# Second attention on TensorE: score and turn steps issued two heads at a time instead of one

## Chip, cores and metric

One NeuronCore of a Trainium2 chip runs the whole program. The metric is the device time of one execution in microseconds, the median of three runs. TensorE multiplies, VectorE and ScalarE move results out of PSUM and do the softmax, GpSimd makes the low halves of weights, and SyncE issues the loads.

## Reference, cut to what matters

Two transformer blocks on 512 tokens of width 1024. The second block holds two attentions of eight heads of width 64, a forgetting attention and a sparse one. Per head and block of 128 queries:

```python
s = einsum('bqhd,bkhd->bhqk', qb, k) * scale + bias      # forget sums, or T5 bias
s = where(allowed, s, -inf)                              # causal, or the top 128 keys
p = softmax(s)                                           # (128 queries x keys)
o = einsum('bhqk,bkhd->bqhd', p, v)
```

The q and k of each pair of heads come from `h @ w_in`, and the gates behind the attention from further columns of the same product. Everything is computed in float32 accuracy: a product is three passes, high x high, high x low and low x high.

## The kernel before, in words

The attention stage runs `p` over `2 * NQ` = 8 passes; a pass holds two heads (one for each half of the 128 partitions), the first four passes are the forgetting attention, the last four the sparse one. In a pass, `n` runs over 8 steps: query block `i = n // 2` (128 queries, `i + 1` blocks of keys) and head `hh = n % 2`. A head's work on one query block goes round the engines:

- `s_step(p, n)` on TensorE: two products for the scores (L981, L982) and one bfloat16 product that adds the mask (L987 causal, L985 selection). It waits until the scores two steps earlier in the same PSUM bank were read.
- `logits` on VectorE (L2380) reads the scores, adds the table and takes the maximum; `exps` on ScalarE (L1579); `weights` on VectorE (L2386, L2389) divides both heads' rows.
- `t_step(p, n)` on TensorE (L995): `i + 1` transposes ("turns") of 128x128 into one PSUM bank for each head, `TURNS = (TR, 3)`. It waits for the divided rows and for the copy that emptied its bank after the head's turns before: `wait(pe, sem(f"probt_ready{hh}"), NT * p + i)`.
- the copy of the turned rows to SBUF: for the even head `turned_even` on VectorE (L2395) and, for the last query block, `turned_last` on ScalarE (L1585); for the odd head always `turned_odd` on ScalarE (L1592).
- `pv(p, i)` on TensorE (L1008): the products with the values, both heads, on halves of the array (128 rows by 64 columns).

Scores run `LOOK = 4` steps ahead of the turns. Between these short pieces TensorE works through `pieces`: a piece is six products of 512 columns (two chunks of 1024 by three passes, L589 in `unit`); four pieces make a `unit`, the q of a later pass (slot 0) or its k (slot 1), later the gates. A unit opens with waits for `lo_ready` (the low halves that GpSimd makes, L550) and `bank_free`.

The order on ScalarE and VectorE is written out by hand too. ScalarE's end of a pass, which matters here:

```python
                turned_last(p)
                if p + 2 < 2 * NQ:
                    q_hi(p + 2, False)
                ...
                coming_exp(p, 6)
                if p + 2 < 2 * NQ:
                    q_hi(p + 2, True)
                turned_odd(p, 3)
                coming_exp(p, 7)
```

Each `q_hi` is two copies of 64x512 (L1565, L1566, then L1568, L1569). ScalarE's start of a pass is `coming_exp(p, 0)`, `turned_odd(p, 0)`, `coming_exp(p, 1)`, `y_evac(p - 1)` (waits for the last `pv` of the pass before), `k_hi(p + 1)`. On VectorE each step is: for even `n`, `weights` of the next query block and `turned_even`; then `logits` four steps ahead; then a `rounds` part of the selection (n = 1, 4, 5, 6 of the first four passes) or a `final_norm` (L2287, n = 2, 4, 5 from pass 5 on); at n = 3 `k_lows` and `y_lows`, at n = 7 `q_lows`.

Of the kernel before, what the change touches and what calls it, by code (L numbers as in the profile page):

```python
# [144 lines left out]
def wait(eng, sem, n):  # L145

    if not isinstance(n, int) or n > 0:
        eng.wait_ge(sem, n)
# [23 lines left out]
def build(nc, tab, x, norm1_g, w_in, conv_w, conv_norm_g, ret_norm_g, w_out, norm2_g, w_up, w_down,  # L172
# [30 lines left out]
    with ctx:  # L203
# [8 lines left out]
        def sem(name):  # L212
            if name not in sems:
                sems[name] = ctx.enter_context(nc.semaphore(name))
            return sems[name]
# [118 lines left out]
        def prob(n):  # L334

            return (prob_evens, prob_odds)[n // 2 % 2][:, n % 2, 0:(n // 2 + 1) * P]
# [238 lines left out]
        def _(pe):  # L575
# [396 lines left out]
            def s_step(p, n):  # L972
                i, hh = n // 2, n % 2
                if n == 0:
                    pe.wait_ge(sem("q_ready"), 2 * p + 3)
                    pe.wait_ge(sem("k_ready"), 2 * p + 2)
                wait(pe, sem("att_logit"), 8 * p + n - 1)
                keys = (i + 1) * P
                bank, at = SA + hh, 2 * (p % 2) + hh
                q = slice(i * P, (i + 1) * P)  # L980
                pe.matmul(ps[:, bank, 0:keys], q_up[:, at, q], k_both[:, at, 0:keys], start=True, stop=False)  # L981
                pe.matmul(ps[:, bank, 0:keys], q_dn[:, at, q], k_both[:, at, 0:keys], start=False, stop=False)  # L982
                if p >= NQ:
                    pe.wait_ge(sem("sel_ready"), i + 1)
                    last = pe.matmul(ps[:, bank, 0:keys], identb[:], sel[:, i, 0:keys], start=False, stop=True)  # L985
                else:
                    last = pe.matmul(ps[:, bank, keys - P:keys], identb[:], causalb[:], start=False, stop=True)  # L987
                last.then_inc(sem("att_s"), 1)

            def t_step(p, n):  # L990
                i, hh = n // 2, n % 2
                pe.wait_ge(sem("att_prob"), 8 * p + n + 1)
                wait(pe, sem(f"probt_ready{hh}"), NT * p + i)
                for j in range(i + 1):
                    last = pe.transpose(ps[:, TURNS[hh], j * P:(j + 1) * P], prob(n)[:, j * P:(j + 1) * P], ident)  # L995
                last.then_inc(sem("att_t"), 1)

            def pv(p, i):

                pe.wait_ge(sem("probt_ready0"), NT * p + i + 1)  # L1000
                pe.wait_ge(sem("probt_ready1"), NT * p + i + 1)
                if i == 0:
                    wait(pe, sem("att_y"), p)
                for j in range(i + 1):
                    for hh in range(2):
                        b = HD * hh
                        at = j * KEYROW + i * P
                        last = pe.matmul(ps[b:b + HD, OU, i * P:(i + 1) * P],  # L1008
                                         vtoks[:, p // NQ, j, p % NQ * P + b:p % NQ * P + b + HD],
                                         probts[hh][:, at:at + P], start=(j == 0), stop=(j == i))  # L1010
                last.then_inc(sem("att_o"), 1)

            def pairs(st, s, i):
                def one(k0):
                    return lambda: unit(st, s, i, u_hi, u_lo, part=(k0, k0 + 2), opens=(k0 == 0), closes=(k0 + 2 == KC))
                return [one(k0) for k0 in range(0, KC, 2)]
# [33 lines left out]
            n = 0  # L1050
# [12 lines left out]
            pieces = [f for g in range(2 * NQ) for s in range(2) for f in pairs(st_att, s, g)]  # L1063
# [4 lines left out]
                pieces.pop(0)()  # L1068
                s_step(0, n)
            for p in range(2 * NQ):  # L1070
                for n in range(8):
                    if n == 1 and p > 0:
                        pv(p - 1, 2)
                        pv(p - 1, 3)
                    if n == 5:
                        pv(p, 0)
                        pv(p, 1)
                    t_step(p, n)
                    coming = 8 * p + n + LOOK
                    if coming < 16 * NQ:  # L1080
                        s_step(coming // 8, coming % 8)
                    pieces.pop(0)()

            def branch(m):
# [1431 lines left out]
```

## Time and profile before

| | |
|---|---|
| three runs, median (lowest to highest) | 1346.47 us (1346.30 to 1347.81) |
| the profiled execution, its time | 1346.44 us |
| its span | 1344.6 us |
| granted clock, mean | 0.999 |
| TensorE busy | 1335.8 us, 99% of the span |
| VectorE / ScalarE / GpSimd busy | 761.0 / 526.8 / 564.4 us |
| attention stage, first scores to last turn | about 666 to 826 us, 8 passes of some 19.5 us |

The span is what the trace covers; the time of an execution is some 1.8 us more, for start and end. A pass begins where the turn of its step 0 starts: 671.45, 690.17, 709.69, 729.21, 748.73, 769.08, 788.89 and 808.74 us. In the timeline a matmul's duration overlaps with its successor's, so distances on TensorE are read from start to start.

### The profile page before, as it was taken

What the parts mean: (1) busy time and instruction counts of PE and PEld (TensorE: products, weight loads), DVE (VectorE), ACT (ScalarE), POOL (GpSimd) and SP (SyncE); (2) the same over time, 40 slices, a digit from 0 to 9 for tenths busy, and PEclk for the clock granted to TensorE, in tenths of its full rate; (3) what the DMA queues carried; (4) which work ended last, traced back from release to release, by engine and by line L of the source; (5) the groups of instructions that cost most, each with busy time, mean ns of one, the idle gap of its engine ahead of it and who ended that gap; (6) DMA issues with size and microseconds to landing.
All of it is one profiled execution on the core that took longest, in us unless ns stands there. A gap on an engine that the chain in (4) does not pass through costs nothing.

```text
span 1344.6 us, 18048 instructions
## 1 busy us (share of the span) xinstructions
PE 1335.8 (99%) x6374; PEld 1093.1 (81%) x6378; DVE 761.0 (57%) x1095; ACT 526.8 (39%) x831; POOL 564.4 (42%) x230
## 2 busy tenths in 40 slices
PE   9999999999999999999999999999999999999998
PEld 8888878888888888887877777888878888888886
DVE  3555678675664654877788774443562241432365
ACT  6344234422323224254466665322355133242333
POOL 5333334554554635525222224444435534345351
PEclk9999999999999999999999999999999999999999
DMA  7223245655655655423322323334423423323231
GB/s 231 80 88 89 89 128 167 181 172 171 195 169 163 180 147 165 111 89 100 63 75 67 95 69 90 110 94 110 127 77 98 122 83 108 92 85 118 78 94 63
DMA packets 212807, 155.74 MB, mean 116 GB/s; under 512 B 8932, under 2 KB 193760, under 8 KB 212744
## 3 DMA queue, kind: packets, MB, share of 16 engines
q1 hardware_dynamic: 212280, 154.43, 39.8%
q8 instruction: 39, 0.64, 0.2%
q10 hardware_dynamic: 464, 0.48, 0.1%
q14 instruction: 24, 0.20, 0.0%
HBM read 152.75 MB, written 4.74 MB: 117 GB/s over the span
## 4 chain that ended last, share of the span: by engine, by line
PE 96%; DVE 1%; issue 1%; POOL 1%; ACT 0%; DVEq 0%; ACTq 0%; POOLq 0%
PE ps L589 66%; PE ps L1148 11%; PE ps L1029 3%; PE ps L1092 3%; PE ps L735 2%; PE ps L995 1%; PE ps L1008 1%; PE ps L1178 1%; PE ps L982 1%; PE ps L981 1%; POOL w_lo L550 1%; PE ps L968 0%; PE ps L652 0%; PE ps L985 0%; PE ps L647 0%
## 5 line engine op out<-in xcount | busy, mean ns | idle before, releaser
L550 POOL TENSOR_TENSOR w_lo<-raw,w_hi 128x1024 fp32r<-128x1024 f32 x222 | 561.4, 2536 | 750.0 <-ACT w_hi L1234 729.9
L589 PE MATMUL ps<-u_hi,w_hi 128*128 128x512 f32 x944 | 376.7, 399 | 0.2 <-issue 0.2
L589 PE MATMUL ps<-u_hi,w_lo 128*128 128x512 f32 x944 | 368.3, 390 | 0.0
L589 PE MATMUL ps<-u_lo,w_hi 128*128 128x512 f32 x944 | 367.6, 389 | 0.0
L1234 ACT ACTIVATE w_hi<-raw 128x1024 fp32r<-128x1024 f32 x222 | 231.8, 1054 | 290.2 <-PE ps L589 112.8
L589 PEld LDWEIGHTS ps<-u_hi,w_lo 128*128 128x128 f32 x944 | 177.2, 188 | 37.8
L589 PEld LDWEIGHTS ps<-u_hi,w_hi 128*128 128x128 f32 x944 | 178.1, 189 | 34.6 <-issue 0.8
L589 PEld LDWEIGHTS ps<-u_lo,w_hi 128*128 128x128 f32 x944 | 177.6, 188 | 34.3
L589 PE MATMUL ps<-y_hi,w_hi 128*128 128x512 f32 x320 | 125.3, 391 | 0.1
L589 PE MATMUL ps<-y_hi,w_lo 128*128 128x512 f32 x320 | 124.5, 389 | 0.0
L589 PE MATMUL ps<-y_lo,w_hi 128*128 128x512 f32 x320 | 124.5, 389 | 0.0
L1454 ACT ACTIVATE nsq<-ps 128x512 f32<-128x512 f32 x64 | 38.3, 598 | 196.4 <-PE ps L589 192.4
L1148 PE MATMUL ps<-w_hi,y_hi 128*128 128x512 f32 x224 | 87.1, 389 | 0.0
L1148 PE MATMUL ps<-w_lo,y_hi 128*128 128x512 f32 x224 | 87.1, 389 | 0.0
L1148 PE MATMUL ps<-w_hi,y_lo 128*128 128x512 f32 x224 | 87.1, 389 | 0.0
L2043 DVE SCALAR_TENSOR_TENSOR acc<-adaw,vec,acc 128x1536 f32<-128x1536 f32 x28 | 82.5, 2947 | 1.8 <-DVE y_lo L2100 1.5
L2160 DVE TENSOR_TENSOR nt<-nsq 128x512 f32<-128x512 f32 x32 | 27.9, 872 | 97.7 <-ACT nsq L1454 97.6
L589 PEld LDWEIGHTS ps<-y_hi,w_hi 128*128 128x128 f32 x320 | 60.1, 188 | 13.9 <-issue 1.1
L589 PEld LDWEIGHTS ps<-y_hi,w_lo 128*128 128x128 f32 x320 | 60.1, 188 | 12.6
L589 PEld LDWEIGHTS ps<-y_lo,w_hi 128*128 128x128 f32 x320 | 60.1, 188 | 12.6 <-issue 0.2
L2182 DVE SCALAR_TENSOR_TENSOR nt<-ps,rinv,gate_row 128x512 f32<-128x512 f32 x21 | 15.8, 751 | 92.2 <-PE ps L1148 92.2
L2095 DVE TENSOR_TENSOR nt<-nsq 128x512 f32<-128x512 f32 x32 | 23.6, 738 | 78.2 <-ACT nsq L1454 77.4
(333 smaller groups left out, 1881.1 us busy)
## 6 DMA issues: line engine op xcount, KB each, us to landing
raw<-w_in SPq DMA_DIRECT2D x69, 512.0 KB, 3.8
raw<-w_mlp SPq DMA_DIRECT2D x64, 512.0 KB, 4.0
adaw<-w_ada SPq DMA_DIRECT2D x32, 768.0 KB, 4.5
raw<-w_up SPq DMA_DIRECT2D x32, 512.0 KB, 6.7
raw<-w_down SPq DMA_DIRECT2D x32, 512.0 KB, 6.0
raw<-w_out SPq DMA_DIRECT2D x16, 512.0 KB, 4.1
bias_rows<-bias_rows SPq DMA_DIRECT2D x4, 635.0 KB
xtok<-x SPq DMA_DIRECT2D x4, 512.0 KB, 7.1
```

Of the source, the lines that this page charges most:

```text
L550: pool.tensor_tensor(w_lo[:, s, :], raw[:, s, :], w_hi[:, s, :], ALU.subtract).then_inc(lo_ready[s], 1)
L589: last = pe.matmul(ps[0:cols, bank, :], w[:, s, c], r[:, k, :], start=(k == ks[0] and w is w_hi and r is r_hi), stop=(k == ks[-1] and w is ...
L735: return pe.matmul(ps[:, i, :], u[:, k, i * P:(i + 1) * P], w[:, k // 2, k % 2 * QW:(k % 2 + 1) * QW], start=(k == 0 and u is u_hi and w i ...
L1029: last = pe.matmul(ps[:, i, :], u[:, k, t], w[:, s, c], start=(k == 0 and u is u_hi and w is w_hi), stop=(k == KC - 1 and u is u_lo))
L1092: last = pe.matmul(ps[:, b, :], w[:, 2, c], r[:, k, :], start=(k == k0 and w is w_hi and r is y_hi), stop=(k == k0 + NQ - 1 and w is w_lo))
L1148: last = pe.matmul(ps[:, i, :], h[:, k, t], w[:, s, c], start=(k == 0 and h is y_hi and w is w_hi), stop=(k == KC - 1 and h is y_lo))
L1234: act.activation(w_hi[:, s, :], raw[:, s, :], ACT.Copy).then_inc(hi_ready[s], 1)
L1454: act.activation(nsq[:, s % 2, :], ps[:, s, :], ACT.Relu).then_inc(bank_free[s], 1)
L2043: dve.scalar_tensor_tensor(a, adaw[:, b, :], c, a, ALU.mult, ALU.add).then_inc(sem("acc_done"), 1)
L2095: dve.tensor_tensor(nt[:, s % 2, :], nsq[:, s % 2, :], nsq[:, s % 2, :], ALU.mult).then_inc(sem("mlp_sq"), 1)
L2160: dve.tensor_tensor(nt[:, s % 2, :], nsq[:, s % 2, :], nsq[:, s % 2, :], ALU.mult).then_inc(sem("mlp_sq"), 1)
L2182: dve.scalar_tensor_tensor(gated[i], ps[:, i, :], facts[:, i:i + 1], gate_row[:, c], ALU.mult, ALU.mult).then_inc(bank_free[i], 1)
```

## The change

Steps are taken in twos. TensorE issues both heads' turns, then both heads' scores, then two pieces (twelve products). The `pv` of the pass before, which stood between steps 0 and 1, stands between steps 1 and 2; the `pv` of query blocks 0 and 1, which stood between steps 4 and 5, stands between steps 5 and 6. The orders of the other engines stay as they are.

```diff
             for p in range(2 * NQ):
-                for n in range(8):
-                    if n == 1 and p > 0:
+                for n in range(0, 8, 2):
+                    if n == 2 and p > 0:
                         pv(p - 1, 2)
                         pv(p - 1, 3)
-                    if n == 5:
+                    if n == 6:
                         pv(p, 0)
                         pv(p, 1)
                     t_step(p, n)
+                    t_step(p, n + 1)
                     coming = 8 * p + n + LOOK
                     if coming < 16 * NQ:
                         s_step(coming // 8, coming % 8)
+                        s_step(coming // 8, coming % 8 + 1)
+                    pieces.pop(0)()
                     pieces.pop(0)()
```

## Rows read from the trace of the kernel before

**Rows 1.** The page: TensorE's busy time, and lines of the chain that ended last

```profile
PE 1335.8 (99%) x6374; PEld 1093.1 (81%) x6378; DVE 761.0 (57%) x1095; ACT 526.8 (39%) x831; POOL 564.4 (42%) x230
...
PE ps L589 66%; PE ps L1148 11%; PE ps L1029 3%; PE ps L1092 3%; PE ps L735 2%; PE ps L995 1%; PE ps L1008 1%; PE ps L1178 1%; PE ps L982 1%; PE ps L981 1%; POOL w_lo L550 1%; PE ps L968 0%; PE ps L652 0%; PE ps L985 0%; PE ps L647 0%
```

**Rows 2.** Waits, 664 to 835 us (total us, times, longest us)

```profile
PEld ps L995 <- DVE prob_odds L2389: 1.2, 5, 0.5
```

**Rows 3.** Busy time by stretch (length, then us busy by engine, granted clock)

```profile
692.00:711.00 19.00, 19.00 (x132) 14.97 (x131) 16.36 (x49) 12.29 (x29) 4.92 (x2) 1.00 0.32 84
```

**Rows 4.** Timeline of TensorE, 669 to 674 us (start us, duration us)

```profile
669.41 0.28 PE L981 MATMUL ps<-k_both,q_up 128*128 128x256 f32 x1
...
671.14 0.28 PE L981 MATMUL ps<-k_both,q_up 128*128 128x256 f32 x1
...
673.42 0.27 PE L995 MATMUL ps<-small,prob_evens 128*128 128x128 f32 x1
```

**Rows 5.** Timeline of TensorE, 705 to 712 us, end of pass 1

```profile
705.32 0.60 PE L995 MATMUL ps<-small,prob_odds 128*128 128x128 f32 x4
...
707.51 0.60 PE L995 MATMUL ps<-small,prob_odds 128*128 128x128 f32 x4
...
709.46 0.39 PE L589 MATMUL ps<-u_hi,w_lo 128*128 128x512 f32 x1
709.69 0.27 PE L995 MATMUL ps<-small,prob_evens 128*128 128x128 f32 x1
...
711.43 0.40 PE L589 MATMUL ps<-u_hi,w_lo 128*128 128x512 f32 x1
711.76 0.32 PE L1008 MATMUL ps<-probt_even,vtoks 128*64 128x128 f32 x1
```

**Rows 6.** Timeline of ScalarE, 706 to 711 us: `turned_last` and `turned_odd` of pass 1

```profile
706.29 0.58 ACT L1585 ACTIVATE probt_even<-ps 128x512 f32<-128x512 f32 x1
...
710.21 0.60 ACT L1592 ACTIVATE probt_odd<-ps 128x512 f32<-128x512 f32 x1
```

**Rows 7.** Timeline of VectorE, 707 to 709 us: logits of step 2 of pass 2

```profile
707.89 0.42 DVE L2380 CUSTOM_DVE_ANT_0 prob_odds<-ps,tab 128x256 f32<-128x256 f32 x1
```

**Rows 8.** Timeline of ScalarE, 765 to 770 us: the same two copies of pass 4

```profile
765.09 0.60 ACT L1585 ACTIVATE probt_even<-ps 128x512 f32<-128x512 f32 x1
...
768.67 0.60 ACT L1592 ACTIVATE probt_odd<-ps 128x512 f32<-128x512 f32 x1
```

**Rows 9.** Timeline of TensorE, 765 to 770 us

```profile
765.13 0.28 PE L985 MATMUL ps<-sel,identb 128*128 128x256 bf16 x1
765.40 0.50 PE L589 MATMUL ps<-u_hi,w_hi 128*128 128x512 f32 x1
...
769.08 0.27 PE L995 MATMUL ps<-small,prob_evens 128*128 128x128 f32 x1
```

**Rows 10.** Timeline of GpSimd, 762 to 766 us

```profile
762.95 2.39 POOL L550 TENSOR_TENSOR w_lo<-raw,w_hi 128x1024 fp32r<-128x1024 f32 x1 [9.14 <-ACT w_hi L1234]
```

**Rows 11.** Timeline of ScalarE, 789 to 790 us: `turned_odd` of pass 5

```profile
789.57 0.60 ACT L1592 ACTIVATE probt_odd<-ps 128x512 f32<-128x512 f32 x1
```

**Rows 12.** Timeline of TensorE, 788 to 789 us: pass 6 begins

```profile
788.89 0.27 PE L995 MATMUL ps<-small,prob_evens 128*128 128x128 f32 x1
```

**Rows 13.** Timeline of VectorE, 675 us: `turned_even` of step 0 of pass 0

```profile
675.19 0.29 DVE L2395 COPY probt_even<-ps 128x128 f32<-128x128 f32 x1
```

**Rows 14.** Timeline of ScalarE, 676 us: `turned_odd` of step 1 of pass 0

```profile
676.73 0.28 ACT L1592 ACTIVATE probt_odd<-ps 128x128 f32<-128x128 f32 x1
```

**Rows 15.** Timeline of TensorE, 675 to 682 us, pass 0

```profile
675.63 0.41 PE L995 MATMUL ps<-small,prob_odds 128*128 128x128 f32 x2
676.01 0.50 PE L981 MATMUL ps<-k_both,q_up 128*128 128x512 f32 x1
...
680.29 0.49 PE L995 MATMUL ps<-small,prob_evens 128*128 128x128 f32 x3
681.07 0.30 PE L981 MATMUL ps<-k_both,q_up 128*128 128x128 f32 x1 [0.29 <-issue]
```

## The prediction

> **What bounds the kernel now.** I read the page first. The reader is to see that TensorE is busy 99% of the span and that the chain that ended last runs nearly all along it, two thirds of it in the products of L589 [rows 1]. So a change can gain only what TensorE loses between its instructions, and it costs whatever TensorE is made to wait. The waits of the attention stage come next: the largest one that another engine causes ahead of the turns sums to 1.2 us in five times [rows 2], against 160 us of stage. A stretch of 19.00 us, one pass, shows TensorE busy for all of it at granted clock 1.00, VectorE for 16.36 and ScalarE for 12.29 us [rows 3]. Neither is full, but both work in a fixed order, so what counts is when a single copy is done. That is read from the timelines, start to start.
>
> **The change, part by part.**
>
> *Instructions.* None is added or removed: the same turns, scores, products, `pv`, copies and loads. Only TensorE's order changes.
>
> *Changes of kind on TensorE.* Before, every step goes products, turns, scores, products. Afterwards two steps share one such round, so about 30 times (60 scores are issued inside the loop) one return to products and one entry to turns are saved. What is a change worth? A step without turns, scores on 256 keys and six products, takes 671.14 - 669.41 = 1.73 us [rows 4]; a step with four turns and the same scores takes 709.69 - 707.51 = 2.18 us [rows 5]. The four turns cost 0.45 us, 0.11 each. A run of four turns lasts 0.60 us with 0.27 for the last one alone, so 0.33 for three starts, also 0.11 each. Entering turns from products costs 0.23, one product's spacing (709.46 to 709.69 [rows 5]). So a turn costs the same whatever stands beside it, and the change of kind costs nothing on its own. One place before shows two short blocks merged, at the start of the stage, where no products separate them: scores on 256 keys, one turn, scores on 384 keys and six products take 673.42 - 671.14 = 2.28 us [rows 4]. With six more products at 0.23 that is 3.67. Apart, they are 1.73 and a step of one turn and 384 keys, 711.43 + 0.23 - 709.69 = 1.97 us [rows 5]: 3.70. Merging saves 0.03 us there, but there a turn follows the mask product, where the change puts scores. Bounds: nothing, or 30 x 0.03 = 0.9 us, doubled to 1.8 for what I read off to 0.01 us. I take 0.5 us gained.
>
> `pv` is entered from products and left for a turn in both orders, and it is 64 columns wide both times. Its entry takes 0.33 instead of 0.23 (711.43 to 711.76 [rows 5]); the number of entries stays. The Trainium skill (TensorEngine Tiling, Key Properties) says that a change of tiling mode drains the engine; by that rule the cost stays, and the sum would be the same.
>
> *The odd head's turns move forward.* This is the part with a price. Before, a score step and six products (and at a pass's start the long `pv` too) lie between an even head's turns and the odd head's. Now they are adjacent. The turns of step 1 of a pass need bank 3, which ScalarE empties with `turned_odd(p - 1, 3)`, and that copy is late: after pass 1 it runs from 710.21 to 710.81 [rows 6], when pass 2 has begun at 709.69 [rows 5]. Before, step 1 comes some 4 us into the pass, behind the long `pv`, and never meets it. In the new order the first turn of step 1 wants to start at 709.69 + 0.11 = 709.80.
>
> How early can the copy be? ScalarE's order ahead of it is `turned_last`, two copies of q, the exp of step 2, two copies of q. In pass 1 this takes 710.21 - 706.29 = 3.92 us from start to start [rows 6], with a wait for logits that VectorE starts at 707.89 [rows 7]. In pass 4, where VectorE is early, it takes 768.67 - 765.09 = 3.58 us [rows 8]. `turned_last` itself needs the turns of step 6, which end at 705.32 + 0.60 = 705.92 in either order [rows 5]. In the new order VectorE gets both heads' scores together and ahead of the products, k is ready as before, and I work its chain out some 0.9 us earlier by the end of the pass (it idles for the odd scores now); so ScalarE is bound by itself: the copy ends at 705.92 + 3.58 + 0.60 = 710.10. From the end of a copy to the turn that it releases goes 675.63 - (675.19 + 0.29) = 0.15 us [rows 13, 15]. So the turn starts at 710.25, 0.45 us late. If VectorE gained nothing it would be 710.81 + 0.15 - 709.80 = 1.16 us.
>
> - Ends of passes 0 to 3: 4 x 0.45 = 1.8 us (bounds 1.8 and 4.6).
> - End of pass 4: the copy ends at 768.67 + 0.60 = 769.27 [rows 8] and is already bound by ScalarE. TensorE lost 0.24 us ahead of that (0.27 from a mask product to the unit's first product, usually 0.04) [rows 9], waiting for w_lo, done at 762.95 + 2.39 = 765.34 [rows 10]. In the new order that unit opens one step of turns and scores (0.8 us) later and doesn't wait: 0.24 gained, and pass 5 wants to begin at 768.84. Stall 769.27 + 0.15 - 768.95 = 0.47 us.
> - End of pass 5: the copy ends at 789.57 + 0.60 = 790.17 [rows 11]; the turn is wanted at 788.89 + 0.11 = 789.00 [rows 12]: 1.32 us late. The chain is held by a slow `final_norm` on VectorE; I give it 0.2 back and take 1.1 us (bounds 0.45 and 1.32).
> - End of pass 6 has no four copies of q, pass 7 no successor: nothing.
> - Pass 0, start: `turned_odd(0, 0)` ends at 676.73 + 0.28 = 677.01 [rows 14]; step 3's turn is wanted right behind step 2's two, at 675.63 + 0.22 = 675.85 [rows 15], and can start at 677.16: 1.3 us late. Later waits of that pass go with it: 0.24 in 675.63 to 676.01 (two turns and the entry to scores take 0.14 when not held) and 0.53 in 680.29 to 681.07 (three take 0.25 so) [rows 15]. Net 0.5 us (bounds 0 and 1.3).
>
> A stall's cover is gone in all these: TensorE's queue is in order, and scores, pieces and the next `pv` stand behind the turn. Late next are the logits, which VectorE then waits for; it has the idle time.
>
> *The even head's scores and the pieces* move back by a turn and a score step, 0.4 to 0.8 us; units open later, which only helps. *`pv`* moves back by about 2 us. ScalarE's `y_evac(p - 1)` now waits for it and k's copies wait behind, but k is wanted four steps into the pass, and `k_lows` on VectorE stands behind logits that are later still. Cost nothing. If that cover were gone, step 4's scores would wait, up to a few tenths a pass.
>
> *Sum:* 1.8 + 0.47 + 1.1 + 0.5 - 0.24 - 0.5 = +3.1 us against the profiled execution's 1346.44, which is 0.03 below the median. Behind the stage TensorE stays the bound, so nothing is given back. Prediction 1346.47 + 3.1 = 1349.6 us, +0.23%. A difference under 0.2% (2.7 us) is about what a measurement of this kernel can't tell from no change.
>
> **Rivals.**
>
> A, forecast: as above, +3.1 us; own range +1.3 to +5. Chance 0.55, most of it (0.47) above 0.2%.
>
> B, no difference: the late copies cost about what merging saves. With stalls at their low ends (1.8 + 0.47 + 0.45, nothing at the start) and the gains at their high end (0.24 + 1.8) the sum is +0.7 us, 1347.2. It needs ScalarE's chain as short as in pass 4 everywhere, for which rows 6 to 8 speak. Chance 0.30.
>
> C, the other side: merging saves more than I read. The place is the three edges of a round (products to turns, turns to scores, mask product to products), each saved 30 times. If each cost as much as an entry to `pv`, 0.10 us [rows 5], the gain would be 3 x 30 x 0.10 = 9 us against 3.6 of waits, net 5.4 us faster, 1341.1. It offsets the waits from 3.6 / 30 = 0.12 us saved per merged round, and shows as faster from 0.21 on. That is what the skill's rule on tiling modes would give if turns counted as a mode of their own. The price of a turn, 0.11 beside anything, speaks against it. Chance 0.08.
>
> D, longer waits: VectorE's chain is not earlier, since the `pv` moved back holds k's copies. Then four ends cost 1.16 each: 3.1 + 4 x 0.71 = +5.9 us, 1352.4. Chance 0.05.
>
> E, clock: longer blocks of turns and short scores let the granted clock fall. The longest new block is some 1.6 us (eight turns at 0.11 and two scores at 0.35); the clock is 1.00 over a whole pass that holds all the `pv`, turns and scores there are now [rows 3]. A fall to 1.2 GHz for one round of 4.4 us would cost up to 4.4 us; 1350.9 for one. Chance 0.02. The skill (TensorE: Matmul & The Clock Gate, Part 4) says that transposes don't count as TensorE's work for the clock the way products do, which speaks against this change.
>
> **How the numbers follow.** The time is A's. Faster by over 0.2%: C, and a little, 0.08. Within 0.2%: B and A's low part, 0.38. Slower: the rest of A, D and E, 0.54. The range takes in B and A and nearly reaches D: 1346.6 to 1352.0 us; outside lie C, D and half of E.
>
> **What the changed profile would show.** The turns of step 1 of passes 1 to 6 wait for ScalarE's L1592, some 0.45 us (about 1.1 before pass 6), with L995 waiting for `probt_odd` where it waited for VectorE only. Step 3 of pass 0 waits over 1 us. The wait of L589 for w_lo in pass 4 is gone. Where no wait falls, a round of two steps takes as long as two steps before, within 0.05 us. I am wrong if that round is shorter by 0.1 us or more, if ScalarE's copy of pass 1 ends before 709.8 us in the old pass's time, or if a wait appears at step 4's or 5's scores. The clock should stay at 1.00.

## The result, and the profile after

The changed kernel takes 1349.95 us (median of 9 runs, 1349.79 to 1350.37) against 1346.35 us (9 runs, 1345.60 to 1347.81): ratio 1.0027, 95% interval 1.0019 to 1.0035. It is 3.6 us slower, clear of the measurement; 1349.6 was forecast.

The page of the changed kernel. TensorE's busy time is the same to 0.1 us as in [rows 1]: it has no more work, it waits more. In the chain that ended last, its share falls from 96% to 92%, and a line of ScalarE has come in:

```profile
PE 1335.8 (99%) x6378; PEld 1094.0 (81%) x6378; DVE 761.6 (56%) x1095; ACT 526.5 (39%) x831; POOL 564.3 (42%) x230
...
PE 92%; DVE 3%; ACT 2%; issue 2%; POOL 1%; DVEq 0%; ACTq 0%; POOLq 0%
```

Next come the waits between 664 and 835 us, those of TensorE that answer to [rows 2]. The turns (L995) now wait for ScalarE's odd copy seven times, six of them at pass ends and one in pass 0; before there was no such row:

```profile
PE ps L995 <- ACT probt_odd L1595: 3.7, 7, 1.1
...
PEld ps L995 <- DVE prob_odds L2392: 0.5, 1, 0.5
```

The "idle" column understates such a wait, since a matmul's duration runs on into it. From start to start it is plain. This is TensorE at the end of pass 1 and the start of pass 2 (answers to [rows 5]): eight turns in a row, and at 710.55 the even head's turn of step 0. The odd head's turn comes 0.59 us behind it, where two turns that wait for nothing are 0.11 apart:

```profile
706.12 1.09 PE L995 MATMUL ps<-small,prob_odds 128*128 128x128 f32 x8
...
710.55 0.28 PE L995 MATMUL ps<-small,prob_evens 128*128 128x128 f32 x1
711.14 0.30 PE L995 MATMUL ps<-small,prob_evens 128*128 128x128 f32 x1 [0.31 <-ACT probt_odd L1595]
```

ScalarE in the same place (answers to [rows 6]). `turned_last` waits for the turns of step 6, the exp behind the first two q copies waits for nobody, and from the first row's start to the last one's it is 3.58 us, the length that ScalarE alone needs [rows 8], no longer 3.92. The copy ends at 710.39 + 0.60 = 710.99, and the turn starts 0.15 later:

```profile
706.81 0.60 ACT L1588 ACTIVATE probt_even<-ps 128x512 f32<-128x512 f32 x1 [0.34 <-PE ps L995]
...
708.53 0.51 ACT L1582 ACTIVATE prob_odds<-prob_odds,mneg 128x256 f32<-128x256 f32 x1
...
710.39 0.60 ACT L1595 ACTIVATE probt_odd<-ps 128x512 f32<-128x512 f32 x1
```

The ends of passes 2 to 4 look like this one. At the end of pass 0 that exp does wait, for VectorE's logits, and the chain takes 3.71 us (686.66 to 690.37):

```profile
688.51 0.51 ACT L1582 ACTIVATE prob_odds<-prob_odds,mneg 128x256 f32<-128x256 f32 x1 [0.16 <-DVE mneg L2383]
```

TensorE in pass 0 (answers to [rows 15]): step 3's first turn is 1.3 us late:

```profile
675.37 0.41 PE L995 MATMUL ps<-small,prob_odds 128*128 128x128 f32 x2
676.88 0.41 PE L995 MATMUL ps<-small,prob_odds 128*128 128x128 f32 x2 [1.11 <-ACT probt_odd L1595]
```

End of pass 5, the longest of the pass ends (answers to [rows 12]), 1.21 us from turn to turn:

```profile
791.32 0.28 PE L995 MATMUL ps<-small,prob_evens 128*128 128x128 f32 x1
792.53 0.30 PE L995 MATMUL ps<-small,prob_evens 128*128 128x128 f32 x1 [0.93 <-ACT probt_odd L1595]
```

One wait is new that the forecast's sum doesn't have, though its list of signs of being wrong names it: a wait at the scores issued at step 5. In pass 5 these are the odd head's first scores of pass 6, and they start 0.23 us after the even head's mask product, where 0.04 is usual. They wait for the logits of the pass's last step, which VectorE ends at 782.07 + 0.68 = 782.75:

```profile
782.59 0.23 PE L985 MATMUL ps<-sel,identb 128*128 128x128 bf16 x1
782.82 0.33 PE L981 MATMUL ps<-k_both,q_up 128*128 128x128 f32 x1
```

```profile
779.12 0.75 DVE L2290 SCALAR_TENSOR_TENSOR xres<-xres,vec,rfin 128x512 f32<-128x512 f32 x1
...
782.07 0.68 DVE L2383 CUSTOM_DVE_ANT_0 prob_odds<-ps,tab 128x512 f32<-128x512 f32 x1
```

The passes, worked out from where the first turn of each stands (the last one to the first branch product), in us. A length from one pass start to the next has the wait of the *previous* pass end in it, as it falls on the pass's second turn:

| pass | 0 | 1 | 2 | 3 | 4 | 5 | 6 | 7 |
|---|---|---|---|---|---|---|---|---|
| before | 18.72 | 19.52 | 19.52 | 19.52 | 20.35 | 19.82 | 19.85 | 23.15 |
| changed | 19.26 | 20.15 | 19.99 | 19.99 | 20.29 | 20.51 | 21.09 | 23.07 |
| wait of step 1's turns | 0 | 0.64 | 0.51 | 0.51 | 0.51 | 0.51 | 1.13 | 0 |

(The last row: distance from the first to the second turn and on to the scores, less 0.108 and 0.028.) From the first scores to the first branch product the stage grew from 165.84 to 169.73 us: +3.89. The spans differ by 3.6 since the stage happens to begin 0.3 us earlier in the profile after.

### The profile page after: what moved, and what is told of

Read it like the earlier page. It is cut to its first block, busy times and chain, and to the rows that moved or that the text cites. A ratio compares the mean times of both kernels' runs of the same rounds, so it can differ in the third digit from the quotient of the medians.

```text
span 1348.2 us, 18052 instructions
## 1 busy us (share of the span) xinstructions
PE 1335.8 (99%) x6378; PEld 1094.0 (81%) x6378; DVE 761.6 (56%) x1095; ACT 526.5 (39%) x831; POOL 564.3 (42%) x230
## 4 chain that ended last, share of the span: by engine, by line
PE 92%; DVE 3%; ACT 2%; issue 2%; POOL 1%; DVEq 0%; ACTq 0%; POOLq 0%
PE ps L589 63%; PE ps L1151 11%; PE ps L1029 3%; PE ps L1095 3%; PE ps L735 2%; PE ps L1008 1%; PE ps L995 1%; PE ps L1181 1%; PE ps L981 1%; PE ps L982 1%; POOL w_lo L550 1%; PE ps L968 0%; PE ps L652 0%; ACT prob_odds L1582 0%; PE ps L942 0%
```

## The experiments

Theory L: the turns of the odd head meet ScalarE's late copies (3.8 us at six pass ends, 0.5 at the start). Rival K: a merged round itself costs time on TensorE. Rival P: the later place of `pv` holds up k's copies and what follows. "Before" in each table row is the kernel before as it was measured beside that kernel, and every ratio is against it. The stage, from the first scores to the first branch product, takes 165.84 us in the kernel before and 169.73 in the changed one.

| kernel | us, median | before | ratio (95%) | stage, us |
|---|---|---|---|---|
| steps 0 and 1 apart | 1346.82 | 1346.00 | 1.0003 (0.9994 to 1.0012) | 166.47 |
| only `pv` moved | 1345.67 | 1346.00 | 0.9997 (0.9988 to 1.0006) | 165.18 |
| turns alone in twos | 1350.05 | 1346.00 | 1.0027 (1.0017 to 1.0038) | 169.63 |
| late copy later | 1353.70 | 1346.04 | 1.0056 (1.0042 to 1.0070) | 173.22 |
| copy early | 1353.75 | 1346.00 | 1.0052 (1.0038 to 1.0066) | 173.22 |
| copy early, division apart | 1346.73 | 1346.04 | 1.0004 (0.9995 to 1.0013) | 166.40 |
| waits out (from pass 1 on) | 1345.34 | 1346.04 | 0.9994 (0.9985 to 1.0003) | 165.11 |
| `final_norm` moved, a single run | 1348.91 | 1346.04 | | 168.88 |

### Steps 0 and 1 apart

```diff
+                for n in range(2):          # t, s, piece; t, s, piece
+                    t_step(p, n)
...
-                for n in range(0, 8, 2):
+                for n in range(2, 8, 2):
```

> The change for steps 2 to 7 of each pass; steps 0 and 1 singly, as before, with the pv of the pass before where the change has it. Theory L: the odd head's first turn of a pass comes 2 us after the even head's, later than the copy by at least 0.8 us, so the 3.8 us at the pass ends go: 1346.1 us; the late turn of step 3 of pass 0 (net 0.5 us) stays. Rival K (a merged round costs by itself): three of four rounds are still merged, so 3/4 of the 3.6 us stay: 1349.0 us.

Three of four rounds are merged as in the change, and the cost is gone: 1346.82 us. Passes 1 to 3 take 19.51 us each. The odd head's turn of step 1 comes at 712.29, 1.97 us after the even head's at 710.32, when the copy (710.15 + 0.60) is long done:

```profile
710.32 0.28 PE L995 MATMUL ps<-small,prob_evens 128*128 128x128 f32 x1
...
712.29 0.27 PE L995 MATMUL ps<-small,prob_evens 128*128 128x128 f32 x1
```

```profile
710.15 0.60 ACT L1601 ACTIVATE probt_odd<-ps 128x512 f32<-128x512 f32 x1
```

K falls. The stage is 0.63 us longer than before. Pass 0 (19.25 us against 18.72) and the waits at step 5's scores (0.2 us each in passes 5 and 6) add 0.9; pass 4 is 0.22 us shorter than before and pass 7 0.08.

### Only `pv` moved

```diff
-                    if n == 1 and p > 0:
+                    if n == 2 and p > 0:
...
-                    if n == 5:
+                    if n == 6:
```

> The kernel before with only the pv moved, to steps 2 and 6. Theory L: no turn comes earlier, ScalarE's wait for the later pv is covered: 1346.4 us within 0.4, and no wait at the scores of step 4 or 5. Rival P (the pv's new place delays k's copies and through them logits and the late copy): a good part of the 3.6 us, 1348 us or more.

No loss: P falls. The stage is 0.66 us shorter than before, all of it from pass 1 on: passes 1 to 3 take 19.49 us, pass 4 takes 19.81 instead of 20.35. The two longest waits of pass 4 before were the one for w_lo [rows 9] and, at 759.72, 0.18 us of the first scores of pass 5, which need the low half of k that VectorE ends at 758.93 + 0.69 = 759.62. Both are gone here. The kernel before, VectorE and then TensorE:

```profile
758.93 0.69 DVE L2417 TENSOR_TENSOR k_both<-ps,k_both 64x512 fp32r<-64x512 f32 x1
```

```profile
759.72 0.30 PE L981 MATMUL ps<-k_both,q_up 128*128 128x128 f32 x1
```

In time that is -0.3 us, which isn't clear of the measurement.

### Turns alone in twos

```diff
                         s_step(coming // 8, coming % 8)
+                    pieces.pop(0)()
+                    if coming < 16 * NQ:
                         s_step(coming // 8, coming % 8 + 1)
                     pieces.pop(0)()
-                    pieces.pop(0)()
```

> The changed order with only the turns in twos (turns, turns, scores, piece, scores, piece) and the pv as in the change. Theory L: all waits for the odd copies stay, 3.8 us at the pass ends and 0.5 net at the start; step 5's scores come a piece later, so the two waits of 0.2 us there go, and merging's small gain with them: 1350.0 us within 0.4. Rival K (cost in the scores back to back, or in twelve products in a row): half or more of the 3.6 us goes, 1348 us or less.

The whole cost is there with nothing but adjacent turns and `pv` in its new place, which alone costs nothing: 1350.05 us. The second turn of pass 3 stands 0.59 us behind the first, as in the changed kernel:

```profile
730.31 0.27 PE L995 MATMUL ps<-small,prob_evens 128*128 128x128 f32 x1
730.90 0.30 PE L995 MATMUL ps<-small,prob_evens 128*128 128x128 f32 x1 [0.32 <-ACT probt_odd L1596]
```

Passes 5 and 6 have no wait at step 5's scores, which come a piece later here.

### The late copy half a microsecond later

```diff
-                turned_odd(p, 3)
                 coming_exp(p, 7)
+                turned_odd(p, 3)
```

> The changed kernel with ScalarE's last odd copy of a pass (turned_odd of query block 3) moved one place later, behind the exp of step 3, some 0.5 us of ScalarE's time. The copies and the exp in front of GpSimd's subtraction are the same in sum, so that doesn't move. Theory L: the turn waits at six pass ends grow by 0.5 us each: 1349.95 + 3.0 = 1353.0 us. Rival K (the merged round costs by itself, and the copy is not what ends the wait): 1350 us.

The dose works: the waits at the six pass ends grow by 0.59, 0.52, 0.53, 0.86, 0.49 and 0.52 us, 3.5 in all, and the stage by the same 3.49. The median is 1353.70 us where the changed kernel's is 1349.95. Pass 3 (the same place as above), 1.11 us between the two turns:

```profile
731.39 0.28 PE L995 MATMUL ps<-small,prob_evens 128*128 128x128 f32 x1
732.50 0.30 PE L995 MATMUL ps<-small,prob_evens 128*128 128x128 f32 x1 [0.83 <-ACT probt_odd L1595]
```

The wait at the end of pass 3 grew by more, 0.86, because the exp that now stands ahead of the copy itself waits there for VectorE's logits, 0.26 us; at the end of pass 2 it waits for nobody. ScalarE at the end of pass 3:

```profile
751.96 0.51 ACT L1582 ACTIVATE prob_odds<-prob_odds,mneg 128x256 f32<-128x256 f32 x1 [0.26 <-DVE mneg L2383]
```

### The copy early

```diff
                 turned_last(p)
+                turned_odd(p, 3)
...
                     q_hi(p + 2, True)
-                turned_odd(p, 3)
```

> The changed order on TensorE; on ScalarE the odd head's last copy of a pass (turned_odd of query block 3) stands right behind turned_last, ahead of the four copies of q. Theory L (the odd head's turns wait for that late copy): the first turns of step 1 of passes 1 to 6 (3.8 us of waits in the changed kernel) don't wait any more. But ScalarE's exp and cast of the next weights then follow the copies of q 0.5 us sooner, so GpSimd's subtraction starts before VectorE's division of query block 1 and may hold it some 2.2 us in every pass, as it did in passes 0 and 4. If that stays hidden, 1346.2 us; if it comes through as waits at step 3's turns and step 5's scores, about 1 us a pass, near 1349. Rival K (the merged round itself costs time on TensorE, whatever the copies do): 1349.9, no change.

The waits at the pass ends are gone, and yet the kernel takes 1353.75 us, 3.8 us more than the changed one. (The 1349 of the expectation is mis-summed: 1346.2 and about 1 us in each of six passes is 1352.) The expectation names the reason, and this is how it looks in pass 2. VectorE's two divisions of query block 1 take 2.53 us, not 0.62, because GpSimd's subtraction began just before them:

```profile
714.34 2.53 DVE L2392 TENSOR_SCALAR prob_odds<-prob_odds,rinv 128x256 f32<-128x256 f32 x2
...
717.11 0.55 DVE L2383 CUSTOM_DVE_ANT_0 prob_evens<-ps,tab 128x384 f32<-128x384 f32 x1
```

```profile
714.07 2.39 POOL L550 TENSOR_TENSOR w_lo<-raw,w_hi 128x1024 fp32r<-128x1024 f32 x1 [6.08 <-ACT w_hi L1237]
```

What hangs on VectorE is then late twice in the pass, step 3's turns by 0.66 us and step 5's scores by 0.49:

```profile
717.92 0.44 PE L995 MATMUL ps<-small,prob_odds 128*128 128x128 f32 x2
718.86 0.41 PE L995 MATMUL ps<-small,prob_odds 128*128 128x128 f32 x2 [0.50 <-ACT probt_odd L1595]
...
723.88 0.23 PE L987 MATMUL ps<-causalb,identb 128*128 128x128 bf16 x1
724.41 0.33 PE L981 MATMUL ps<-k_both,q_up 128*128 128x128 f32 x1 [0.30 <-DVE mneg L2383]
```

### The copy early, and the division ahead of q_lows

```diff
                         coming_weights(p, n)
+                        if n == 0 and 0 < p < 2 * NQ - 1:
+                            q_lows(p + 1)
...
-                    if n == 7 and p + 2 < 2 * NQ:
-                        q_lows(p + 2)
```

> The changed order with the late copy moved ahead of the four copies of q, and on VectorE the division of query block 1 (weights) ahead of q_lows instead of behind it, so that it is over before GpSimd's subtraction starts. Theory L with the collision as the cause of the slowness of the run with the early copy alone: divisions in passes 1 to 6 take 0.35 us each again, no wait at the pass ends, 1349.95 - 3.8 = 1346.2 us, up to 0.6 more where q_lows now delays the logits ahead of step 5's scores in the last passes. Rival (copies of q made later cost by themselves, not through GpSimd): 1350 or more, with fast divisions.

This tells the collision from the later q copies. The copies of q are as late as in the kernel above, but the division comes first and takes 0.62 us again; GpSimd begins behind it:

```profile
711.40 0.62 DVE L2392 TENSOR_SCALAR prob_odds<-prob_odds,rinv 128x256 f32<-128x256 f32 x2
```

```profile
712.19 2.40 POOL L550 TENSOR_TENSOR w_lo<-raw,w_hi 128x1024 fp32r<-128x1024 f32 x1 [6.25 <-ACT w_hi L1237]
```

The kernel takes 1346.73 us: with every round still merged, moving one ScalarE copy (and the division out of GpSimd's way) brings the stage to within 0.6 us of the kernel before. Passes 1 to 3 take 19.48 us. The waits left are those of pass 0 and those at step 5's scores, 0.2 us in pass 5 and 0.55 in pass 6.

### All waits out

```diff
-                coming_exp(p, 0)
                 turned_odd(p, 0)
+                coming_exp(p, 0)
...
-                    if p > NQ and n in (2, 4, 5):
+                    if p > NQ and n in (4, 5, 6):
...
```

(These edits stand on top of those of the last kernel.)

> As the run with the early copy and the division ahead of q_lows, and two more edits: ScalarE's first odd copy of a pass ahead of the exp of step 4 (takes the 1.3 us wait at step 3's turns of pass 0), and final_norm of step 2 moved to step 6 (takes the wait of 0.2 us at step 5's scores in passes 5 and 6). Theory L: hardly any wait of TensorE left in the stage, 1345.2 us, and what it then gains on the kernel with only pv moved (1345.7) is merging's own worth plus pass 0's waits. Rival K: above 1348.

The kernel takes 1345.34 us. Its stage takes 165.11 us against 165.18 with only `pv` moved. So here the merged order and the single order stand side by side, both without waits from pass 1 on. In pass 0 the 1.3 us wait is gone with the move of the copy (18.77 us, against 19.28 in the last kernel), and two shorter ones of 0.24 and 0.48 us stand later in the pass, much as in the kernel before. The merged order without the waits, start of passes 1 and 2 (19.48 us):

```profile
691.45 0.38 PE L995 MATMUL ps<-small,prob_evens 128*128 128x128 f32 x2
...
710.93 0.28 PE L995 MATMUL ps<-small,prob_evens 128*128 128x128 f32 x1
```

Only `pv` moved, the same two (19.49 us):

```profile
689.52 0.27 PE L995 MATMUL ps<-small,prob_evens 128*128 128x128 f32 x1
...
709.01 0.27 PE L995 MATMUL ps<-small,prob_evens 128*128 128x128 f32 x1
```

Merging four rounds is worth 0.01 us a pass in passes 1 to 3 and nothing in passes 4 to 6 (19.81 us in both). Pass 7, which issues no scores in its second half, gains 0.07 (23.07 us against 23.14). The kernel is the fastest of all in the median, but its interval (0.9985 to 1.0003) takes in no change, so it isn't shown to beat the kernel before.

### `final_norm` moved

The second edit of the last kernel, alone on the changed kernel.

> The changed kernel with final_norm of step 2 moved to step 6. If VectorE's final_norm between the logits of steps 6 and 7 is what makes step 5's scores wait in passes 5 and 6 (0.2 us each), both waits are gone in this profile and the waits at the pass ends stay. If the later pv is the cause, they stay.

Both waits of step 5's scores are gone (0.04 us from the mask product to the scores). The waits at the pass ends stay, but that of the end of pass 5 falls from 1.13 us to 0.69:

```profile
782.30 0.23 PE L985 MATMUL ps<-sel,identb 128*128 128x128 bf16 x1
782.34 0.31 PE L981 MATMUL ps<-k_both,q_up 128*128 128x128 f32 x1
```

## Why the forecast came out

Against the prediction's own terms, in us of the stage:

| step of the forecast | forecast | measured |
|---|---|---|
| ends of passes 0 to 3, late odd copy | 4 x 0.45 = 1.8 | 0.64 + 3 x 0.51 = 2.17 |
| end of pass 4 | 0.47 | 0.51 |
| end of pass 5 | 1.1 | 1.13 |
| pass 0, net | 0.5 | 0.54 |
| pass 4, waits of before that go | -0.24 | -0.54 |
| step 5's scores, passes 5 and 6 | 0 | +0.42 |
| merging, and what else | -0.5 | -0.34 |
| sum | +3.1 | +3.89 |

(The pass-4 figure is 20.35 us less the 19.81 of the kernel with only `pv` moved; the changed kernel's own pass 4, without its 0.51 at the start, takes 19.78. The last line's measured value is what the others leave.)

- *The mechanism* of the main cost was right: turns that were 2 to 4 us apart became neighbours, and the second needs a bank that ScalarE empties 4 us after the turns that filled it. Steps 0 and 1 apart take the cost away, turns alone in twos bring all of it, a later copy raises it by its own delay, an early copy removes it.
- *The chain on ScalarE* was rightly sized from pass 4: 3.58 us, bound by ScalarE, with 0.15 us from copy to turn. The single pass ends came out 0.06 us longer than summed: the turn starts 0.48 us late and the scores behind it lose 0.03 more. The end of pass 0 is longer, 0.64, since the exp in its chain waits 0.16 us for logits; there VectorE is not as early as the forecast took it to be. Why is left open.
- *"The even head's scores and the pieces move back"* is the step that missed something: it leaves out that the odd head's scores move forward by a piece. In passes 5 and 6 they meet logits that `final_norm` holds up, 0.21 us each. The prediction counts a wait at these scores among the signs of being wrong, thinking of the later `pv`. The sign came, but not that cause: `pv` moved alone does no harm, and with `final_norm` elsewhere the wait goes.
- *Changes of kind* were priced too high. The 0.03 us read at the start of the stage doesn't come back at the others: in passes 1 to 6 a merged round saves under 0.01 us, so taking 0.5 for merging was wrong in size. Part of the 0.34 us that the last line leaves is `pv`'s place, some 0.03 us a pass in passes 1 to 3, and 0.07 is pass 7. The reading that a turn "costs the same whatever stands beside it" is not right either; two effects cancel. In the kernel before, the first product behind a mask product (128 columns) holds its successor 0.31 us (669.69 to 670.00) and not 0.23, and a turn with scores behind it only 0.03 us (671.45 to 671.48) and not 0.11. A merged round has one of each less: 0.08 us saved, 0.08 lost.

```profile
669.69 0.48 PE L589 MATMUL ps<-u_hi,w_hi 128*128 128x512 f32 x1
670.00 0.40 PE L589 MATMUL ps<-u_lo,w_hi 128*128 128x512 f32 x1
...
671.45 0.28 PE L995 MATMUL ps<-small,prob_evens 128*128 128x128 f32 x1
671.48 0.42 PE L981 MATMUL ps<-k_both,q_up 128*128 128x384 f32 x1
```

- *Pass 4* lost more waits than the one listed: the 0.18 us for k's low half went too.
- *The sum* is 0.8 us short of the stage, and errors in it cancel: the pass ends and step 5's scores cost 0.9 us more than listed, merging gave 0.16 less, pass 4 gained 0.3 more. The 3.6 us of the time are nearer to the forecast than the 3.89 of the stage only by luck: ahead of the stage, where the change does nothing, the two profiles differ by 0.3 us.

What the rivals of the prediction became: B took merging to save 0.06 us a round (1.8 us in 30 rounds), and C needed more than 0.12; in passes 1 to 6 it saves under 0.01. D (VectorE's chain not earlier) is out by the 3.58 us in the profile after. As for E, the granted clock is 1.00 between 692 and 711 us in the changed kernel too, with eight turns in a row:

```profile
692.00:711.00 19.00, 18.82 (x128) 14.79 (x126) 16.17 (x47) 11.94 (x29) 4.94 (x2) 1.00 0.31 84
```

The Trainium skill (TensorE: Matmul & The Clock Gate, Part 4) would have longer blocks of transposes count less as work for the clock; at this length, 1.1 us of turns, the trace shows no fall.

## What to carry to other kernels

When work is regrouped on an engine that is always busy, look not at what the grouping saves but at each instruction that it moves *forward*, and at when the last thing it needs is ready, on the other engines' own order. Here a saving of 0.01 us a pass stood against one copy a pass that was 0.5 us too late. And before a copy is moved to cure that, check what else starts from its place in the queue: here the move alone brought GpSimd's work onto VectorE's division and cost twice what it saved.

## What the runs showed of the hardware that was not expected

- *Division beside GpSimd's subtraction.* VectorE's `tensor_scalar` on SBUF (128x256, f32) takes 0.35 us, two together 0.62. One that starts 0.07 us *before* GpSimd's 128x1024 subtraction is not slowed. One that starts behind GpSimd's start lasts until 0.15 us after GpSimd's end: 2.26 to 2.54 us at the start of passes 1 to 6 of the kernel with the copy early, 2.47 in pass 4 of the kernel before. In the changed kernel the margin is that narrow: in pass 2 the second division starts at 712.44 and GpSimd at 712.50.

```profile
712.17 0.62 DVE L2392 TENSOR_SCALAR prob_odds<-prob_odds,rinv 128x256 f32<-128x256 f32 x2
```

```profile
712.50 2.55 POOL L550 TENSOR_TENSOR w_lo<-raw,w_hi 128x1024 fp32r<-128x1024 f32 x1 [6.67 <-ACT w_hi L1237]
```

In its pass 4 the second division starts at 752.51, 0.03 us behind GpSimd, and takes 2.52 us. No turn or score there waits for it.

```profile
752.24 2.79 DVE L2392 TENSOR_SCALAR prob_odds<-prob_odds,rinv 128x256 f32<-128x256 f32 x2
```

```profile
752.48 2.40 POOL L550 TENSOR_TENSOR w_lo<-raw,w_hi 128x1024 fp32r<-128x1024 f32 x1 [6.65 <-ACT w_hi L1237]
```

- *The order of short products hardly matters in sum.* A single change of kind does: a turn holds a turn behind it 0.11 us and scores behind it 0.03; a product holds the next one 0.23 us, but 0.31 when it stands behind a mask product of 128 columns. Still, two rounds merged into one take what two took apart, within 0.01 us (19.48 against 19.49 us for a pass of four).
